# An encoder layer on eight cores: all stages rewritten, expert selection stepped into the dense experts

### What does this kernel compute?

```python
for l in range(DEPTH):                                  # DEPTH 1, x is (2, 8192, 1024)
    z = _rmsnorm(x, norm_mix[l]) @ w_in[l]              # 1024 -> 2560
    x_lru, gate, q, k, v = jnp.split(z, splits, axis=-1)
    y_a = _rg_lru(x_lru, ...) * jax.nn.gelu(gate)       # conv of 4, two gates, scan over all positions
    y_b = _chunk_attention(q, k, v, rel_bias[l])        # 8 heads of 64, own chunk of 64 and the 8 before
    y = jnp.concatenate([_rmsnorm(y_a, ...), _rmsnorm(y_b, ...)], axis=-1)
    x = x + y @ w_out[l]
    x = x + _memory_cross_attention(...)                # 4 heads of 256 into 256 memory tokens
    x = x + _peer(_rmsnorm(x, norm_ffn[l]), w_query[l], sub_keys[l], expert_u[l], expert_v[l])
return _rmsnorm(x, norm_final)

# _peer: 8 heads; scores of 2 x 128 sub-keys a head, top 16 of each, sums 16 x 16, top 16 of those,
# softmax weights g; out = sum over the 128 chosen (head, rank) of g * gelu(x . u[idx]) * v[idx]
```

### What does the change do?

All stages are rewritten. Tokens come in transposed by the host, 1024 prefix tokens a block. The prefix projects raw x and scales by the norm afterwards; the convolution is four diagonal matmuls, the sigmoids are tanh. Keys, values and queries of all own tokens are kept in SBUF. In attention one VectorE operation adds the bias and takes the row maximum. The memory's keys and values are folded with the query and output weights, and the sub-keys with the query weights. Both expert tables are copied to bfloat16 in HBM during the early stages. The residual goes through HBM. The experts take a quarter (512 tokens) at a time in 128 slots; in each slot one step of the next quarter's selection and weights is issued between them. Candidates are 60 sums per head instead of 256, and the one-hots are bfloat16 with bfloat16 inputs. The steps of the first quarter run ahead of all experts.

```diff
-        for stage in (stage_a, stage_b, stage_c):
-            with ExitStack() as mem:
-                stage(mem)
-        with ExitStack() as mem:
-            slots = [sb(mem, "slot" + q, [128, NT], F32) for q in "IJG"]
-            for stage in (stage_d, stage_e):
-                with ExitStack() as own:
-                    stage(own, *slots)
-        for stage in (stage_f, stage_g):
-            with ExitStack() as mem:
+        stage_prefix()
+        stage_own()
+        stage_b()
+        stage_m()
+        stage_c()
+        stage_def()
...
+        def cast_rows(k):
+
+            src, dst, j = (uT_d, ub_d, k // 2) if k % 2 == 0 else (ev_d, vb_d, k // 2)
+            pool.dma_start(out=dst[j * 512:(j + 1) * 512, :], in_=src[j * 512:(j + 1) * 512, :]).then_inc(S["cast%d" % (k % 2)], 16)
...
+                    for b in range(NPB):
+                        more = b + 1 < NPB
+                        P(b, 0)
+                        P(b, 1)
+                        C(b, 0)
+                        P(b, 2)
+                        G(b, 0)
+                        C(b, 1)
+                        P(b, 3)
+                        if more:
...
+                    def C(b, cc):
+                        k = 4 * b + cc
+                        t = ring("C", k)
+                        pe.wait_ge(S["ev"], k + 1)
+                        for h in range(2):
+                            m = mm_group(t[:, h * 512:(h + 1) * 512], [(dg[:, 4 * cc + j, :], xl[:, cc, h * 512 + j:h * 512 + j + 512])
+                                                                       for j in range(4)])
+                        m.then_inc(S["C"], 1)
...
+                    def chain(k):
+                        b, cc = divmod(k, 4)
+                        u = u1[k % 2]
+                        dve.wait_ge(S["tg"], 2 * k + 2)
+                        if k >= 2:
+                            dve.wait_ge(S["scn"], k - 1)
+                        dve.tensor_scalar(out=u[:], in0=ti[:, cc, :], scalar1=0.5, scalar2=0.5, op0=ALU.mult, op1=ALU.add).then_inc(S["u1"], 1)
+                        dve.wait_ge(S["u1"], 3 * k + 1)
+                        dve.tensor_tensor(out=u[:], in0=u[:], in1=xc[:, cc, :], op=ALU.mult).then_inc(S["u1"], 1)
+                        dve.wait_ge(S["u1"], 3 * k + 2)
+                        dve.wait_ge(S["sq"], k + 1)
+                        dve.tensor_tensor(out=u[:], in0=u[:], in1=mb[:, cc, :], op=ALU.mult).then_inc(S["u1"], 1)
+                        dve.wait_ge(S["u1"], 3 * k + 3)
+                        if k >= 1:
+                            dve.wait_ge(S["hs"], k)
+                        dve.tensor_tensor_scan(out=hh[:], data0=a[:, cc, :], data1=u[:], initial=hst[:, cc:cc + 1],
+                                               op0=ALU.mult, op1=ALU.add).then_inc(S["scn"], 1)
+                        dve.wait_ge(S["scn"], k + 1)
+                        dve.tensor_tensor(out=hst[:, cc:cc + 1], in0=hh[:, 1023:1024], in1=pflag[:, b:b + 1], op=ALU.mult
+                                          ).then_inc(S["hs"], 1)
+
...
+            LRU_ORDER = (("X", 0), ("X", 1), ("C", 0), ("X", 2), ("G", 0), ("X", 3), ("C", 1), ("Q", 0), ("G", 1), ("Q", 1), ("C", 2),
+                         ("Q", 2), ("G", 2), ("C", 3), ("Q", 3), ("G", 3), ("T", 0), ("T", 1), ("T", 2), ("T", 3))
...
+                    def normed(b):
+                        dve.wait_ge(S["orb"], b + 1)
+                        for kc in range(8):
+                            if b >= 2 and kc == 0:
+                                dve.wait_ge(S["oV"], 4 * (b - 1))
+                            dve.scalar_tensor_tensor(out=hT[b % 2][:, kc, :], in0=xT[:, kc, :], scalar=smalls[:, SM_MIX + kc:SM_MIX + kc + 1],
+                                                     in1=rb[:], op0=ALU.mult, op1=ALU.mult).then_inc(S["ohT"], 1)
...
+                            dve.tensor_tensor_reduce(out=Sn[g % 2][:], in0=pS[g % 2][:, 0:640], in1=abias[:, h, :], op0=ALU.add, op1=ALU.min,
+                                                     scale=-1.0, scalar=1e38, accum_out=nm[t % 2][:, h:h + 1]).then_inc(S["bnm"], 1)
...
+                        elif u < 24:
+                            dc, half = divmod(u - 8, 2)
+                            if u == 8:
+                                freed(pe, 2)
+                                freed(pe, 3)
+                            for j in range(2):
+                                h = 2 * half + j
+                                m = mm_group(p[:, j * 256:(j + 1) * 256], [(w_qT[:, 2 * h + i, dc * 128:(dc + 1) * 128], kvT[:, 2 * h + i, :])
...
+                        elif kind == "W":
+                            p = ring_big("W", t)
+                            c, half = divmod(t, 2)
+                            pe.wait_ge(S["wqi%d" % c], 16)
+                            for j in range(8):
+                                o = 8 * half + j
+                                m = pe.matmul(p[:, j * 128:(j + 1) * 128], lhsT=wqry[:, c, o, :], rhs=skb[:, o, :], start=True, stop=True)
+                            m.then_inc(S["cW"], 1)
...
+            NS = 128
+            SEL0, NSEL, E0 = 7, 19, 85
+            e_step = {E0 + k + k // 16: k for k in range(32)}
+            N = NG * NS
...
+                def run(step, slot):
+
+                    for s in range(NS):
+                        step(0, s, 0)
+                        step(0, s, 1)
+                    for n in range(N + 14):
+                        slot(n, lambda half, n=n: step(n // NS + 1, n % NS, half) if n // NS + 1 < NG else None)
...
+                        if s - 1 in e_step:
+                            k = 32 * G + e_step[s - 1]
+                            pe.wait_ge(S["oh"], 3 * k + 3)
+                            for j in (0, 1) if half == 0 else (2, 3):
+                                p = ring(("E", k, j))
+                                for t in range(4):
+                                    m = pe.matmul(p[:, t * 128:(t + 1) * 128], lhsT=ohj[k % 2][:, j, :, t], rhs=rig[k % 2][:, j, :, t],
+                                                  start=True, stop=True)
+                                m.then_inc(S["pw"], 1)
+
+                    def slot(n, fill):
+                        g, r = divmod(n, NS)
+                        if n < N:
+                            c, a = divmod(n, 2)
+                            if a == 0:
+                                pe.wait_ge(S["ut%d" % (c % 3)], 16 * (c // 3 + 1))
+                            if n >= 3:
+                                pe.wait_ge(S["ge"], n - 2)
+                            mm_group(pA[n % 3][:], [(ut[c % 3][:, a, kc, :], hf[g % 2][:, kc, :]) for kc in range(8)]).then_inc(S["up"], 1)
+                        fill(0)
+                        if 8 <= n < N + 8:
+                            R, o = divmod(n - 8, 8)
+                            t, half = divmod(o, 2)
+                            if o == 0:
+                                pe.wait_ge(S["vt%d" % (R % 2)], 16 * (R // 2 + 1))
+                                pe.wait_ge(S["gw"], 8 * (R + 1))
+                            if n >= 10:
+                                pe.wait_ge(S["add"], n - 9)
+                            mm_group(pO[n % 2][:], [(gw[R % 2][:, i, t * 128:(t + 1) * 128],
+                                                     vt[R % 2][:, i // 2, i % 2 * 1024 + half * 512:i % 2 * 1024 + half * 512 + 512])
+                                                    for i in range(8)]).then_inc(S["dn"], 1)
+                        fill(1)
+
+                    run(step, slot)
+
+                def act_f():
+                    def step(G, s, half):
...
+                    def select(G, t):
...
+                        for part in spread(16, 2):
+                            for o in part:
+                                then(dve.max(out=tv[:, o, 0:8], in_=sc[:, o, :]))
+                            yield
+                        for part in spread(16, 3):
+                            for o in part:
+                                dve.wait_ge(S["tk"], tk - 15)
+                                then(dve.max_index(out=ti[:, o, 0:8], in_max=tv[:, o, 0:8], in_values=sc[:, o, :]))
+                            yield
+                        for part in spread(16, 3):
...
+                        sums(0, 0, 1, 0, 16, False)
+                        sums(16, 1, 3, 0, 8, False)
+                        sums(40, 4, 12, 0, 1, True)
+                        sums(52, 4, 4, 1, 2, True)
+                        tk_done()
+                        for h in range(8):
+                            then(dve.max(out=ts[:, h, 0:8], in_=cand[:, h, :]))
...
+                        for w, rank in ((0, A), (1, B)):
+                            tk_done()
+                            then(dve.tensor_tensor(out=eq[:], in0=rank.unsqueeze(2).to_broadcast([128, 8, 16, 16]),
```

(138 more changed lines are left out.)

2826 lines of the change are left out of this document (1429 added, 1397 removed).

### Where does the old version spend its time?

How to read it: one execution, slowest core, us unless ns; L and a number is a source line. 1 busy time by engine, 2 the same in 40 slices (tenths; PEclk the granted TensorE clock), 3 DMA queues, 4 the chain that set the end, 5 groups by cost and what they waited for, 6 DMA issues and landing times.

```text
span 6088.0 us, 74835 instructions; the slowest of 8 cores (5911.8 to 6088.0 us)
## 1 busy us (share of the span) xinstructions
PE 3413.6 (56%) x21200; PEld 2160.4 (35%) x21200; DVE 3583.7 (59%) x7629; ACT 2132.9 (35%) x4850; POOL 211.5 (3%) x399
## 2 busy tenths in 40 slices
PE   3333344566646511111112233249999999999996
PEld 1111112344323311111112222236666666666664
DVE  6777643555533278777889999963333333444345
ACT  4555441444423200001005667632322223333333
POOL 0000001000000000000000000010000100010000
PEclk7666665666667755555555555568888888999998
DMA  3111003000030100000001112242222332234222
GB/s 81 42 42 49 28 7 78 11 15 15 1 63 1 32 1 0 0 0 1 1 0 56 83 83 90 105 101 60 60 60 60 73 78 60 67 72 86 65 65 80
DMA packets 101501, 284.18 MB, mean 47 GB/s; under 512 B 9328, under 2 KB 11632, under 8 KB 98928
## 3 DMA queue, kind: packets, MB, share of 16 engines
q1 hardware_dynamic: 52960, 191.82, 9.1%
q0 software_dynamic: 48144, 87.58, 8.6%
HBM read 291.42 MB, written 75.50 MB: 60 GB/s over the span
## 4 chain that ended last, share of the span: by engine, by line
PE 46%; DVE 29%; issue 14%; ACT 7%; DMA 2%; DVEq 1%; POOL 0%; ACTq 0%; SPq 0%; POOLq 0%
PE ps_pO L1554 16%; PE ps_pA L177 16%; PE ps_pj L177 7%; DVE sb_ohj L1412 5%; DVE sb_eqi L1413 4%; PE ps_pjb L177 3%; DVE sb_eq L1356 1%; DVE sb_eq L1360 1%; DVE sb_lxc L432 1%; DVE sb_n_junk L142 1%; ACT sb_PT L798 1%; DVE sb_sc L1316 1%; DVE sb_n_xs L158 1%; PE ps_pO L710 1%; DVE sb_sbs L877 1%
## 5 line engine op out<-in xcount | busy, mean ns | idle before, releaser
L1554 PE MATMUL ps_pO<-sb_vt,sb_gw 128*128 128x512 bf16 x4096 | 1163.4, 405 | 8.4
L1603 DVE TENSOR_TENSOR sb_gw<-sb_ge,sb_wsl 128x256 bf16<-128x256 f32 x1024 | 435.0, 425 | 1226.4 <-ACT sb_ge L1572 1191.9
L177 PE MATMUL ps_pA<-sb_hfT,sb_ut 128*128 128x256 bf16 x8192 | 1149.4, 288 | 1.7 <-DVE sb_hfT L172 1.7
L177 PEld LDWEIGHTS ps_pA<-sb_hfT,sb_ut 128*128 128x128 bf16 x8192 | 840.9, 103 | 357.9 <-issue 127.3
L1572 ACT ACTIVATE sb_ge<-ps_pA 128x256 f32<-128x256 f32 x1024 | 400.4, 391 | 1342.6 <-PE ps_pA L177 1248.2
L1554 PEld LDWEIGHTS ps_pO<-sb_vt,sb_gw 128*128 128x128 bf16 x4096 | 419.6, 102 | 361.2 <-issue 207.0
L1428 PE MATMUL ps_pW<-sb_rig,sb_ohj 128*128 128x128 bf16 x2048 | 238.5, 302 | 539.0 <-ACT sb_rig L1439 401.3
L1267 PE MATMUL ps_pTs<-sb_ident_f,sb_isel 128*128 128x128 f32 x16 | 7.2, 447 | 877.2 <-DVE sb_gsel L1374 877.2
L167 PE MATMUL ps_pT<-sb_ident_b,sb_n_xs 128*128 128x128 bf16 x912 | 106.5, 300 | 556.1 <-DVE sb_n_xs L158 522.1
L1428 PEld LDWEIGHTS ps_pW<-sb_rig,sb_ohj 128*128 128x128 bf16 x2048 | 199.3, 138 | 578.4 <-issue 578.1
L1450 ACT ACTIVATE sb_Wst<-ps_pW 128x512 bf16<-128x512 f32 x512 | 269.5, 610 | 224.5 <-PE ps_pW L1428 224.5
(11 more groups left out here) (205 smaller groups left out, 5046.0 us busy)
## 6 DMA issues: line engine op xcount, KB each, us to landing
wd_scratch<-sb_Wst SPq DMA_DIRECT2D x16, 4096.0 KB, 11.2
sb_wsl<-wd_scratch SPq DMA_DIRECT2D x128, 512.0 KB, 3.9
sb_ut<-uT POOLq DMA_DIRECT2D x128, 256.0 KB, 12.9
sb_vt<-ev POOLq DMA_DIRECT2D x128, 256.0 KB, 14.2
sb_xtmp<-xprev SPq DMA_DIRECT2D x48, 512.0 KB, 5.2
sb_x_res<-xown SPq DMA_DIRECT2D x16, 512.0 KB, 5.1
sb_xtmpb<-xown SPq DMA_DIRECT2D x16, 512.0 KB, 3.3
y<-sb_ot SPq DMA_DIRECT2D x16, 512.0 KB, 2.7
```

The costliest lines, as they stand in the source:

```text
L177: m = pe.matmul(out_ap, lhsT=l, rhs=r, start=(i == 0), stop=(i == n - 1))
L1554: m = pe.matmul(pO[q][:], lhsT=gw[n % 3][:, t * 128:(t + 1) * 128], rhs=vt[g % 2][:, i, half * 512:(half + 1) * 512], start=(i == 0), stop ...
L1603: dve.tensor_tensor(out=gw[n % 3][:].rearrange("p (a t) -> p a t", a=2), in0=ge[n % 3][:].rearrange("p (a t) -> p a t", a=2), in1=wsl[r % ...
```

### How long did it take before?

| what | us |
|---|---|
| measured, median of 3 | 5937.0 |
| the profiled execution's own span (slowest core, core 1) | 6088.0 |
| spans of its eight cores | 5911.8 to 6088.0 |
| first load of the attention stage | 940 |
| first load of the cross-attention stage | 1697 |
| first load of the selection stage | 2068 |
| first long matmul group of the experts | 4062 |
| busy: PE, VectorE, ScalarE, POOL | 3413.6, 3583.7, 2132.9, 211.5 |

### What was expected?

PE's expert matmuls were to bound the later part, hiding three quarters' selection and weights; early stages went by VectorE and PE time. 1130 us early plus 2650 behind gave 3780, with a little for stalls 3820, range 3500 to 4200.

### What happened to the run time?

Faster: a run takes 33.1% less time than it did.

The rewritten kernel takes 3978.9 us (median of 4), the kernel before 5945.1 us in the same comparison: a ratio of 0.6693, 95% interval 0.6671 to 0.6715. The profiled execution's own span is 3978.0 us on core 3.

The account below looks back on a forecast made before the run.

Parts of the forecast that it names:

- the predicted 2650 for the rest: Everything from the selection on: 3 x 600, plus 465 for the last quarter, plus 380 for the first selection, instead of about 3900.
- Three of four quarters carry the selection and weights of the next: Experts: selection and weights of the next quarter run between expert matmuls; a carrying quarter takes about 600 us.
- The 0.233: Experts: us for each 512 matmul columns, read at clock 0.95; 8192 such matmuls take 1910 us.
- 3.6 us for the one-hots if two-byte operands run at twice the rate: Expert slots: VectorE's one-hot time in a 3.7 us slot, with the rate taken from 0.386 us for 640 elements.
- The first quarter's selection and weights alone, 380 us: Ahead of all experts: the first quarter's selection stands alone and takes 380 us.
- The last quarter, 465 us: End of the experts: the last quarter, the one of four that carries nothing, takes 465 us.
- The early stages, 1130 us: Before the selection: prefix with loads 310, own tokens 250, attention 270, folding 60, cross-attention 240; 1130 in place of about 2070.
- I add little for barriers and stalls: Whole kernel: little added to the 3780 us sum of stages, for a forecast of 3820 us.
- The slow side, a clock near 0.5 throughout: Whole kernel: PE's clock stays near 0.5, 2750 us of PE work takes 5500, ending near 6000; chance of slower 0.02.

### Why was the prediction right, and where it was wrong?

The prediction was 3820 us in 3500 to 4200, by a sum of stage times; the kernel takes 3979. The direction and the mechanism held, work hidden beside full-rate experts. The sum did not hold in its parts: the early stages took 455 us more than predicted and everything behind them 257 less. That the total stayed inside the range is in part luck, as the 1585 us of the early stages and the predicted 2650 for the rest would have made 4235, outside it.

The main cause of the outcome: selection, weights and the norms ahead of the experts stood alone for 1986 us, with PE busy for 196 of 1152 us in the selection and 263 of 830 in the weights, and now stand alone for 313 us. This has two parts, the larger first. First, the work itself became cheaper: with every quarter's selection and weights run by themselves, not stepped into the experts, the four stretches take 1225 us in all, 761 less than before. The weights stage rebuilt with two-byte one-hots, put alone into the kernel before, saved 322 us of the total. The cheaper selection was tried by no run; by the traces VectorE's wait for the scores fell from 200 to 48 us over all tiles, and the top-16 steps over the candidate sums, 60 instead of 256 a head, from 239 to 108 us. Second, stepping three quarters into the experts saved another 591 us: undone alone, the kernel takes 4570 instead of 3979 us. The early stages gave 462 us and the experts' own time about 127 (1882 to 1755 us where nothing was stepped into them), by the traces; which part of the rewrite made them so was not tried for either.

Point by point:

- "Three of four quarters carry the selection and weights of the next", 600 us each: right in kind, too large. They take 530, 548 and 544 us. The larger part of the miss is the bare quarter: the prediction had 8192 matmuls of 512 columns at 0.233 us, 478 us a quarter, and it takes 422 to 438, at 0.216 us a matmul. The 0.233 was read on a core with clock 0.95, from experts of which two matmuls in three have 256 columns; another core of the same execution, at clock 1.00, gives 0.223 (3357 matmuls in 500 us). The rest is what carrying adds: about 122 us predicted, 108 measured. The prediction added VectorE's uneven slices to PE's time, but the chain shows PE without a gap in the slots with one-hots. Of the 108 us some 97 are PE's own added matmuls (busy 519, 535 and 532 us, against 422, 436 and 436 with nothing stepped in): the one-hots, 32 slots of two groups of 0.94 us, are 60, and the scores, 128 matmuls of 512 columns at 0.216 us, 28. The other 11 are short waits of PE for VectorE and ScalarE (idle 11 to 13 us in a carrying quarter, 0 to 2 in a bare one).
- "3.6 us for the one-hots if two-byte operands run at twice the rate": right, three passes of 1.22 us, though the 0.386 us that it leaned on were those of a scaling with one tensor and these passes have two. The condition mattered: with the index table in four bytes two of the passes took 2.30 us and the kernel 190 us more.
- The first quarter's selection and weights alone, 380 us: 313. The selection took 41 us a tile of 128 tokens (1605 to 1769 us for four) and the weights about 120 us.
- The last quarter, 465 us: 458. With the three carrying quarters and the first selection the prediction had 2650 us behind the early stages; it was 2393, 257 less.
- The early stages, 1130 us "by VectorE and PE time": this is the step that failed. They take 1585 us. Own tokens (255 for 250) and memory folding (48 for 60) were near; the prefix with its loads took 475 for 310, the attention 455 for 270, the cross-attention 352 for 240. Busy time was the wrong measure, as no engine is full there: in the prefix's 430 us PE is busy for 216, VectorE for 186 and ScalarE for 163. The runs showed what stood in its place. VectorE, in order, waited 177 us for ScalarE's decay; with one operation moved behind the scan chain the kernel took 66 us less. The residual's loads in the cross-attention waited beside the copies of the expert tables; without the 24 copies that run beside attention and cross-attention the kernel took 119 us less, all in the cross-attention. The bias table waited behind weights that only the next stages need; with those held back that wait fell from 74 to 24 us and the kernel took 28 us less. For the rest of the attention, whose time did not change when the copies went, the cause is not settled: PE busy 278 of 450 us at clock 0.64 and VectorE 188 point to the chain between engines, which was not tried.
- "I add little for barriers and stalls": 40 us, where the early stages alone needed 455 more.
- The slow side, a clock near 0.5 throughout: it came up only where PE was idle for much of the time, 0.57 in the standing selection and 0.64 in the attention. In the experts it was 0.99 from the first quarter on.

### What carries over to other kernels?

Where one stage leaves TensorE idle and another fills it, cut both by tokens and step one into the other, but make the stepped-in work cheap first: here the cheaper work gave 761 us and the stepping 591, and only the first quarter stays exposed. In this kernel the stepped-in work was free on VectorE up to the length of a slot (5.3 us), and cost its matmul time, 97 us a quarter, on PE, which was full; size slots so. For stages in which no engine is full, don't forecast from busy time: look for in-order operations that wait for a later result, and for bulk copies ahead of small loads.

### What did the runs show of the hardware?

- The clock followed PE's load closely in both directions: 0.57 to 0.58 in each of four standing stretches of 302 to 315 us (PE busy for 117 to 119), not far above the lower level of 0.5 (1.2 GHz), and 0.99, the upper level, in each quarter of experts directly behind one. Alternating them cost the experts no clock that these stretches show.
- On VectorE a comparison of 2048 elements took 1222 ns with table and column in two bytes and 2297 ns with the table alone in four; the output was two-byte in both. A three-operand product over 512 elements with two-byte tile and output and a four-byte factor took 746 ns (sb_ohT), as much as the all-four-byte one of the convolution in the kernel before (747 ns).
- The one operation that adds the bias, negates and takes the row's extreme took 822 ns for 640 elements out of PSUM. Before, the reduction alone took 820 ns and the two additions 686 and 282 ns.
- Beside copies from HBM to HBM on the GpSimd queue, 2 MB written each, ScalarE waited up to 48 us for a 512 KB load of another queue; without them the longest such wait was 5.8 us. The Trainium skill says in "DMA: Bandwidth & Descriptors", section "Issuing engines are not separate DMA queues", that DMAs of all issuing engines run on the same 16 engines and interleave; by that rule, the trace agrees, 192 us of such waits with the copies and 62 without.
